# Sums of squares for the norms: added on GpSimd and VectorE ahead of TensorE's ones-matmul

### Which function is being tuned?

```python
D_MODEL, SEQ, DEPTH, D_FF, EPS = 1024, 2048, 2, 2816, 1e-6

def rmsnorm(x, g):
    xf = x.astype(jnp.float32)
    y = xf * lax.rsqrt(jnp.mean(xf * xf, axis=-1, keepdims=True) + EPS)
    return (y * g.astype(jnp.float32)).astype(x.dtype)

def layernorm(x, g, b):
    xf = x.astype(jnp.float32)
    mu = jnp.mean(xf, axis=-1, keepdims=True)
    var = jnp.mean(jnp.square(xf - mu), axis=-1, keepdims=True)
    ...

def conformer_conv(z, w_dw, b_dw, ln_g, ln_b):
    a, gate = jnp.split(z, 2, axis=-1)
    y = a * jax.nn.sigmoid(gate)
    y = causal_depthwise_conv(y, w_dw) + b_dw          # 512 channels, width 31
    return jax.nn.silu(layernorm(y, ln_g, ln_b))

def reference(...):
    for l in range(DEPTH):
        xn = rmsnorm(x, norm_mix[l])
        proj = xn @ w_in[l]
        ...
        y_a = spatial_gating(...)
        y_b = conformer_conv(z_b, ...)
        y_c = sliding_window_attention(...)
        y_d = short_gated_conv(z_d, sc_w[l])
        ...
        merged = jnp.einsum('bsnd,nbsd->bsd', gates, branch)
        x = x + merged @ w_out[l]
        hn = rmsnorm(x, norm_ffn[l])
        gate, up = jnp.split(hn @ w_gate_up[l], 2, axis=-1)
        x = x + (jax.nn.silu(gate) * up) @ w_down[l]
    return rmsnorm(x, norm_final)
```

### Which lines change?

Squares are still made on ScalarE. A small class takes each of them. For `eng=None` every square goes to a ones-matmul as before. Otherwise the first n - 1 squares are added on the named engine (f32 partial sums, the last of them rounded to bf16), and two ones-matmuls add that sum and the last square. The engine is GpSimd for the first norm of H = 1, 2, 3, for the convolution's norm, and for the final norm of H = 2; it is VectorE for the norm before the FFN (key "f") of every half and for the final norm (key "y") of H = 3, which works on 256 columns at a time.

```diff
--- before.py
+++ after.py
@@ -940,6 +940,37 @@
         for g in range(4):
             stt(T1[:, g, :], b[:, g * 128:(g + 1) * 128], sm[:, SM_SGB + g:SM_SGB + g + 1], sbt[:, g, :], ALU.mult, ALU.add)
 
+    class Adder:
+
+
+        def __init__(self, stat, n, cols, eng):
+            self.stat = stat
+            self.n = n
+            self.cols = cols
+            self.eng = eng
+            self.i = 0
+            self.acc = None
+
+        def mm(self, s, start, stop):
+            pe([mmp(self.stat.all(), onesb.all(), s, start, stop)], [self.cols], reserve=0)
+
+        def square(self, x):
+            s = bft((self.cols,))
+            act(s.all(), x, AF.Square)
+            i, n = self.i, self.n
+            self.i += 1
+            if self.eng is None:
+                self.mm(s.all(), i == 0, i == n - 1)
+            elif i == 0:
+                self.acc = s
+            elif i < n - 1:
+                a = bft((self.cols,)) if i == n - 2 else (f32t((self.cols,)) if i == 1 else self.acc)
+                tt(a.all(), self.acc.all(), s.all(), ALU.add, eng=self.eng)
+                self.acc = a
+            else:
+                self.mm(self.acc.all(), True, False)
+                self.mm(s.all(), False, True)
+
 
     def norm1_unit(H, b):
         l, h = divmod(H, NH)
@@ -961,10 +992,9 @@
 
         def go():
             stat = bank()
+            add = Adder(stat, 8, NB, "pool" if H else None)
             for k in range(8):
-                s = bft()
-                act(s.all(), buf[:, k, :], AF.Square)
-                pe([mmp(stat.all(), onesb.all(), s.all(), k == 0, k == 7)], [512], reserve=0)
+                add.square(buf[:, k, :])
             rs = stat_rstd(stat.all(), 1.0 / D)
             for k in range(8):
                 stt(xn[:, k, b * NB:(b + 1) * NB], buf[:, k, :], sm[:, SM_NMIX + k:SM_NMIX + k + 1], rs.all(), ALU.mult, ALU.mult)
@@ -1233,10 +1263,9 @@
             cs = slice(b * NB, (b + 1) * NB)
             b1, b2 = bank(), bank()
             pe([mmp(b1.all(), onesb.all(), yC[:, c, cs], c == 0, c == 3) for c in range(4)], [512] * 4)
+            add = Adder(b2, 4, NB, "pool")
             for c in range(4):
-                s = bft()
-                act(s.all(), yC[:, c, cs], AF.Square)
-                pe([mmp(b2.all(), onesb.all(), s.all(), c == 0, c == 3)], [512], reserve=0)
+                add.square(yC[:, c, cs])
             mean = f32t()
             act(mean.all(), b1.all(), AF.Identity, scale=1.0 / 512)
             var = f32t()
@@ -1284,13 +1313,13 @@
 
         n2 = {}
 
+        adds = {}
+
         def square_acc(key, j, c0, n):
             if j == 0:
                 n2[(key, c0)] = bank((n,))
-            stat = n2[(key, c0)]
-            s = bft((n,))
-            act(s.all(), xcur[:, j, c0:c0 + n], AF.Square)
-            pe([mmp(stat.all(), onesb.all(), s.all(), j == 0, j == 7)], [n], reserve=0)
+                adds[(key, c0)] = Adder(n2[(key, c0)], 8, n, "dve" if key == "f" or H == 3 else "pool")
+            adds[(key, c0)].square(xcur[:, j, c0:c0 + n])
 
         def wout_unit(j, b):
             p = bank()
```

### What did one profiled run look like?

The page is one execution under the profiler, slowest core; times in us unless marked ns, Lnnn a source line. Parts: engine busy times, 40 slices in busy tenths (PEclk is TensorE's granted clock), DMA queues, the critical chain, the costliest instruction groups (busy, mean ns, idle before and its releaser), DMA issues.

```text
span 2441.4 us, 35545 instructions; the slowest of 8 cores (2431.3 to 2441.4 us)
## 1 busy us (share of the span) xinstructions
PE 2377.3 (97%) x12170; PEld 1113.5 (46%) x12170; DVE 1475.7 (60%) x2433; ACT 861.9 (35%) x1760; POOL 456.7 (19%) x519
## 2 busy tenths in 40 slices
PE   6999999999999999999999999999999899999998
PEld 2444444444444444444444444444444344444445
DVE  5287433899758543499939644379975764332213
ACT  3166443311135444412115554331114554331112
POOL 0041333000014234100002233400000333320000
PEclk9999999999999999999999999999999899999999
DMA  7122448433552337643364234844336324453433
GB/s 166 36 50 53 78 96 194 81 71 69 119 121 47 66 59 154 147 86 69 77 145 80 53 69 105 190 75 81 60 70 131 82 53 79 92 136 66 77 60 93
DMA packets 51217, 221.97 MB, mean 91 GB/s; under 512 B 4960, under 2 KB 9312, under 8 KB 40416
## 3 DMA queue, kind: packets, MB, share of 16 engines
q0 software_dynamic: 26640, 163.59, 37.6%
q1 hardware_dynamic: 24400, 56.10, 6.8%
HBM read 366.47 MB, written 16.78 MB: 157 GB/s over the span
## 4 chain that ended last, share of the span: by engine, by line
PE 92%; DVE 3%; DMA 3%; issue 1%; ACT 0%; POOL 0%; SPq 0%; DVEq 0%; ACTq 0%; POOLq 0%
PE psum L789 91%; DVE arena L859 1%; PE psum L793 1%; DMA y<-arena 1%; DVE arena L842 1%; DMA arena<-x 1%; DVE arena L865 1%; DMA arena<-rope 1%; DVE arena L852 0%; DMA arena<-win 0%; ACT arena L825 0%; POOL arena L842 0%; SPq L877 0%; ACT arena L831 0%; DVE arena L1029 0%
## 5 line engine op out<-in xcount | busy, mean ns | idle before, releaser
L789 PE MATMUL psum<-arena 128*128 128x512 bf16 (+3 forms) x11674 | 2359.9, 364 | 56.9 <-ACT arena L825 19.8
L789 PEld LDWEIGHTS psum<-arena 128*128 128x128 bf16 (+1 forms) x11674 | 1084.7, 99 | 1317.0 <-issue 123.5
L825 ACT ACTIVATE arena<-psum 128x512 f32<-128x512 f32 (+1 forms) x536 | 318.6, 598 | 933.9 <-PE psum L789 933.1
L859 DVE SCALAR_TENSOR_TENSOR arena<-arena 128x1024 f32<-128x1024 bf16 (+4 forms) x664 | 625.5, 983 | 29.6 <-ACT arena L825 21.5
L859 DVE SCALAR_TENSOR_TENSOR arena<-arena,psum 128x512 f32<-128x512 f32 (+1 forms) x288 | 196.3, 686 | 377.6 <-PE psum L789 342.6
L842 POOL TENSOR_TENSOR arena<-arena 128x512 bf16<-128x512 f32 (+1 forms) x264 | 331.5, 1262 | 480.6 <-DVE arena L859 401.9
L825 ACT ACTIVATE arena<-arena 128x512 bf16<-128x512 f32 (+6 forms) x386 | 208.0, 577 | 326.1 <-DVE arena L842 160.7
L842 DVE TENSOR_TENSOR arena<-psum,arena 128x512 bf16<-128x512 f32 (+1 forms) x288 | 193.4, 686 | 154.1 <-PE psum L789 138.8
L842 DVE TENSOR_TENSOR arena<-arena,psum 128x512 f32<-128x512 f32 (+2 forms) x100 | 66.2, 662 | 173.7 <-PE psum L789 172.3
L825 ACT ACTIVATE arena<-psum,arena 128x192 bf16<-128x192 f32 (+5 forms) x286 | 122.2, 439 | 82.1 <-PE psum L789 59.2
L831 ACT COPY arena<-psum 128x1024 bf16<-128x1024 bf16 (+2 forms) x108 | 83.3, 774 | 158.3 <-PE psum L789 108.7
(11 more groups left out here) (21 smaller groups left out, 224.6 us busy)
## 6 DMA issues: line engine op xcount, KB each, us to landing
arena<-wgu POOLq DMA_DIRECT2D x44, 1024.0 KB, 7.5
arena<-win POOLq DMA_DIRECT2D x48, 768.0 KB, 6.4
arena<-win POOLq DMA_DIRECT2D x27, 1024.0 KB, 9.9
arena<-wdn POOLq DMA_DIRECT2D x32, 704.0 KB, 6.0
arena<-x SPq DMA_DIRECT2D x24, 512.0 KB, 8.5
arena<-wbr POOLq DMA_DIRECT2D x16, 768.0 KB, 8.9
arena<-wout POOLq DMA_DIRECT2D x8, 1024.0 KB, 13.4
xmid<-arena SPq DMA_DIRECT2D x16, 512.0 KB, 8.5
```

Source lines behind the costliest of these rows:

```text
L789: return ((lambda: nc.tensor.matmul(o.ap, lhsT=l.ap, rhs=r.ap, start=start, stop=stop)), [l, r], [o])
L825: return nc.scalar.activation(out=o.ap, in_=i.ap, func=func, **kw)
L859: vec("dve", o, nel(a), lambda: nc.vector.scalar_tensor_tensor(out=o.ap, in0=a.ap, scalar=(sc.ap if isinstance(sc, Ref) else sc), in1=b.ap ...
```

### What were the times without the change?

| | |
|---|---|
| Time, median of 3 runs | 2442.73 us (2442.15 to 2808.71) |
| The profiled execution's own time | 2442.41 us |
| Its span, slowest core | 2441.4 us (cores: 2431.3 to 2441.4) |
| Mean granted TensorE clock, that core | 0.992 |
| TensorE matmuls busy | 2377.3 us, 97%, 12170 instructions |
| VectorE busy | 1475.7 us, 60% |
| ScalarE busy | 861.9 us, 35% |
| GpSimd busy | 456.7 us, 19% |
| TensorE in the chain that ended last | 92% of the span |
| TensorE idle behind ScalarE / VectorE's adds and products / VectorE's scalar_tensor_tensor | 19.8 / 17.5 / 8.1 us |

### What was predicted before the run?

TensorE, busy for 97% of the span, was taken to bound the kernel: 26.9 us of matmuls less 2.6 and 1 for two places and 1 for the new order, 22 us saved, gave 2421 us, range 2409 to 2438.

### Did it help?

The kernel now needs 0.89% less time.

The changed kernel takes 2421.2 and 2421.6 us where the kernel before takes 2442.2 to 2445.8 us. The ratio is 0.9911, with a 95% interval from 0.9893 to 0.9928: about 22 us, 0.9%. Two more executions of the changed kernel took 2525.7 and 2650.6 us, with a lower granted clock on the cores of one die; ratios and ranges here leave out such executions, of any kernel, that took over 1.5% longer.

What follows compares the result with a forecast made beforehand.

Steps and rivals of the forecast that it cites:

- The count and the price: All shortened norms: 124 matmuls of 512 columns fewer on TensorE at 0.217 us each, 26.9 us saved.
- The adds: Norms: 64 adds on GpSimd, some 81 us, and 72 on VectorE, under 51 us; no time charged for them.
- 2.6 us ahead of the last FFN: Before the last FFN: VectorE's scalings feed TensorE, so the 2.6 us saved in that projection may vanish.
- The seven matmuls at twice the usual cost: Ahead of the last FFN: seven matmuls in 3.15 us, 0.45 us each, read as TensorE fed by VectorE's scaling.
- The 1 us for the last norm: Last norm: the final chain stays the same, so 1 us of the matmul saving is given up.
- the new order, put down at 1 us: Whole kernel: 1 us allowed for the plan's new order and final matmuls that wait for a chain of two engines.

### Why was the prediction right?

The count and the price were right. The prediction took 124 matmuls of 512 columns at 0.217 us off TensorE, 26.9 us. Where TensorE is full it came out to the tenth: the three stretches from the mixers to the FFN lost 24 matmuls each and 5.2 us each, 15.7 us together, and half 2's FFN and down projection lost 12 and 2.7 us. With only the matmuls left out and nothing added, the order of work kept, the kernel took 2418.1 to 2419.9 us beside 2441.4 to 2444.3: the matmuls are the whole gain. It is 24 us and not 26.9, for not every matmul lay where TensorE is full: the four in the first half's mixers gave nothing, and the twelve ahead of the last FFN 1.9 us. The Trainium skill, "TensorE: Matmul & The Clock Gate", section "Wait — 56ns, not 53.3ns?", gives 215.7 ns from start to start for 512 columns at the full clock; 160.00 us for 737 matmuls in the last FFN, 0.217 us each, agrees.

The adds were held to be free, and they are but for 0.6 us ahead of the last FFN. They keep GpSimd busy for 76.9 us and VectorE for 42.0 us more, forecast as 81 us and under 51. With all 136 adds left out and the order kept most executions took 2420.6 to 2423.3 us, as with them (2421.2 and 2421.6), and the long wait in the first half's mixers stayed at 6.2 us.

The prediction gave up 2.6 us ahead of the last FFN, because VectorE's scalings feed TensorE there. The size was right: that stretch took 107.2 us before and 107.4 after, and with its norm put back on eight ones-matmuls 107.2 again. The reason was only part of it. With the old order and only the matmuls gone the stretch was 1.9 us shorter, so the saving can be had; in the new order it isn't, and leaving out the adds brings back 0.6 us of it. The seven matmuls at twice the usual cost, which the prediction read there, ran at a granted clock of 0.5 (2199.0 to 2202.4 us). That doesn't set the stretch: before the change it took 107.2 us on each of the eight cores, with 0, 3.4 or 6.8 us at that clock near its end. This fits a TensorE that is fed by VectorE's scalings, as the prediction had it.

The 1 us for the last norm was right as well. From its FFN to the end the last half lost 2.6 us of matmuls and became 1.0 us shorter on the slowest core and 1.8 us in the mean of the eight, so 1.6 and 0.8 us less than its matmuls. The last timeline rows before:

```profile
2429.71 3.25 DVE L859 SCALAR_TENSOR_TENSOR arena<-arena 128x256 f32<-128x256 f32 x8 [0.92 <-ACT arena L825]
...
2433.95 0.27 PE L789 MATMUL psum<-arena 128*128 128x256 bf16 x1 [2.96 <-ACT arena L825]
...
2435.40 3.25 DVE L859 SCALAR_TENSOR_TENSOR arena<-arena 128x256 f32<-128x256 f32 x8 [2.10 <-ACT arena L825]
```

and after:

```profile
2410.32 0.27 PE L789 MATMUL psum<-arena 128*128 128x256 bf16 x1 [0.96 <-ACT arena L825]
2410.59 6.42 DVE L859 SCALAR_TENSOR_TENSOR arena<-arena 128x256 f32<-128x256 f32 x16 [0.92 <-ACT arena L825]
```

The last wait of PE is shorter (0.96 us instead of 2.96), but VectorE does the scalings of the last two parts in one row of 6.42 us behind it, where one of the two rows of 3.25 us had been done before.

The term that was mis-sized is the new order, put down at 1 us. In the first half's mixers alone it cost 3.4 us on the slowest core and 3.4 to 5.4 us on the eight: from the V projection to the last score reduction the stretch grew from 225.1 to 228.5 us there. Its four matmuls fewer gave nothing in the old order, so none of their 0.9 us is set against this. In the new order the eight Silu activations behind the convolution's norm, of both blocks of tokens, stand in one row on ScalarE, where there were two rows of four, and two copies out of psum, which TensorE's matmuls write, stand behind that row. TensorE waited 6.16 us for the copies, which free the psum bank that its next matmuls write, where it had waited 1.90. A granted clock of 0.5 came with it for 6.8 us on all eight cores; before it was 3.4 us on two cores and none on six. This is shown from two sides. With the two copies moved ahead of six of the Silus, all else kept, the wait was 1.94 us, the stretch 224.7 us and the whole 2416.4 to 2417.7 us. With only the convolution's norm changed the wait of 6.16 us was there, and the stretch took 229.1 us instead of 225.1. That kernel took 2444.7 to 2446.8 us beside 2442.1 to 2446.3, no less although it had 16 matmuls fewer, but here the last half's mixers lost time too (240.8 us beside 235.1), which stays unexplained. The Trainium skill, "Perfetto Trace Analysis", section "Tensor Engine Instruction (MATMUL, LD_WEIGHTS)", says that ScalarE is strictly first in, first out; the rows agree, for the copies waited for six Silus with which they share no data.

That the sum came out at 2421 us all the same is in part luck: the way into and through the mixers of halves 1 and 2 gave 2.5 and 3.8 us, where 0.9 each was due. Some of that is clock (in half 2 the clock was 0.5 for 6.8 us before and for 3.4 us after); the run in the old order had 2.0 and 1.8 us there, so the rest came with the new order and was not taken apart. Half 3's mixers lie behind a load of the rotation tables, and their stretch moves by some us from core to core (232.2 to 237.4 us before, 233.7 to 237.3 after); its 2.2 us on this core, 0.8 in the mean of the eight, are not explained.

The main cause, outright: 112 matmuls of 512 columns and 24 of 256 fewer on an engine that was busy for 97% of the span. The same engine order with only them gone took 24 us off, and the change kept about 22.

### What carries over to other kernels?

Where one engine has no idle time in a stretch, price a change there by instructions taken out times the measured time of one, and move what replaces them to engines with room; in this case that held to 0.1 us in 5.2. Where the kernel's order is found by a planner, or by anyone who lays all engines' work out anew, look at the engines that work in order near each point that the change shortens: independent work bunched ahead of one small copy that frees a buffer can cost more than the local saving. Cut both traces at the same work and compare stretch by stretch, since a total that fits can be a sum of terms that don't.

### What did the runs show of the hardware?

Before the change TensorE's wait of 1.90 us near 190 us was the same on all eight cores, but only on cores 2 and 5 the granted clock fell to 0.5, which is 1.2 GHz, for 3.4 us behind it. The first half's mixers took 225.1 us on these two and 223.4 us on the other six: 3.4 us at half the clock cost 1.7 us. With the two copies moved the wait was 1.94 us, the clock fell for 3.4 us on cores 0 and 2 alone, and the mixers took 224.7 us on all eight: there it cost nothing.

With the wait of 6.16 us all eight cores of the changed kernel show 6.8 us at 0.5. It began 1.0 to 4.0 us before the wait ended (on core 2 at 190.8 us, against 193.03), so only a part of it fell on work, on core 2 4.6 us.
